# Adding the two halves of an attention output on chip, with a third turn bank and a new order on ScalarE

**Profiler page.** The page is one execution under the profiler, slowest core; times in us unless marked ns, Lnnn a source line. Parts: engine busy times, 40 slices in busy tenths (PEclk is TensorE's granted clock), DMA queues, the critical chain, the costliest instruction groups (busy, mean ns, idle before and its releaser), DMA issues.

```text
span 1612.5 us, 26493 instructions
## 1 busy us (share of the span) xinstructions
PE 1561.5 (97%) x10156; PEld 1465.6 (91%) x10156; DVE 1021.9 (63%) x1981; ACT 694.2 (43%) x1376; POOL 207.3 (13%) x360
## 2 busy tenths in 40 slices
PE   8999999999999999888899999999999999999997
PEld 8999999999999999776798899999999999888886
DVE  6645544465556544464675777766677776679865
ACT  6335555566556644242353642222322223434453
POOL 3012222110000010022001000000121212110000
PEclk9999999999999999999999999999999999999998
DMA  6153434434345356969455323332344455776442
GB/s 212 29 161 117 144 114 135 136 104 128 120 136 160 98 148 184 233 214 244 140 164 190 126 79 105 110 105 71 103 152 149 149 159 183 249 226 189 144 129 86
DMA packets 197036, 234.91 MB, mean 146 GB/s; under 512 B 23960, under 2 KB 145338, under 8 KB 196392
## 3 DMA queue, kind: packets, MB, share of 16 engines
q1 hardware_dynamic: 168928, 140.80, 30.9%
q0 software_dynamic: 27984, 92.42, 17.0%
HBM read 171.09 MB, written 62.15 MB: 145 GB/s over the span
## 4 chain that ended last, share of the span: by engine, by line
PE 86%; DVE 6%; DMA 3%; issue 3%; ACT 2%; POOL 0%; SPq 0%; DVEq 0%; ACTq 0%
PE ps L2465 24%; PE ps L2466 24%; PE ps L2467 24%; PE ps L2531 4%; PE ps L2549 3%; PE ps L2571 1%; DMA rinv_ab_a<-rinv_a_d 1%; PE ps L2572 1%; PE ps L2586 1%; PE ps L2778 1%; DMA w_raw<-in_w_out_dram 1%; PE ps L2777 1%; DVE sprob L1696 1%; DVE e_lo L2107 1%; ACT pb_hi L1199 1%
## 5 line engine op out<-in xcount | busy, mean ns | idle before, releaser
L2465 PE MATMUL ps<-h_hi,w_hi 128*128 128x384 f32 (+1 forms) x816 | 274.0, 336 | 1.4 <-DVE h_lo L1668 1.4
L2467 PE MATMUL ps<-h_hi,w_lo 128*128 128x384 f32 (+1 forms) x816 | 266.5, 327 | 0.0
L2466 PE MATMUL ps<-h_lo,w_hi 128*128 128x384 f32 (+1 forms) x816 | 266.2, 326 | 0.0
L2465 PE MATMUL ps<-t_hi,e_hi 128*128 128x272 f32 x704 | 202.7, 288 | 0.9 <-DVE silu L2122 0.9
L2466 PE MATMUL ps<-t_lo,e_hi 128*128 128x272 f32 x704 | 202.9, 288 | 0.0
L2467 PE MATMUL ps<-t_hi,e_lo 128*128 128x272 f32 x704 | 202.1, 287 | 0.0
L2465 PEld LDWEIGHTS ps<-h_hi,w_hi 128*128 128x128 f32 x816 | 153.4, 188 | 3.3 <-DVE h_lo L1668 1.6
L2465 PE MATMUL ps<-b_hi,e_hi 128*128 128x272 f32 x528 | 152.6, 289 | 2.3 <-DVE silu L2122 1.1
L2466 PEld LDWEIGHTS ps<-h_lo,w_hi 128*128 128x128 f32 x816 | 153.6, 188 | 0.5 <-issue 0.5
L2467 PEld LDWEIGHTS ps<-h_hi,w_lo 128*128 128x128 f32 x816 | 153.2, 188 | 0.0
L2466 PE MATMUL ps<-b_lo,e_hi 128*128 128x272 f32 x528 | 152.2, 288 | 0.0
(11 more groups left out here) (373 smaller groups left out, 3627.8 us busy)
## 6 DMA issues: line engine op xcount, KB each, us to landing
w_raw<-in_w_gu_dram SPq DMA_DIRECT2D x104, 256.0 KB, 3.4
w_raw<-in_w_in_dram SPq DMA_DIRECT2D x68, 256.0 KB, 3.3
zg_d<-stg POOLq DMA_DIRECT2D x28, 544.0 KB, 3.0
act_d<-act POOLq DMA_DIRECT2D x44, 272.0 KB, 2.7
s_d<-s_sum POOLq DMA_DIRECT2D x44, 256.0 KB, 3.3
f_raw<-s_d SPq DMA_DIRECT2D x44, 256.0 KB, 2.8
f_raw<-act_d SPq DMA_DIRECT2D x33, 256.0 KB, 2.9
o_d<-ost POOLq DMA_DIRECT2D x64, 128.0 KB, 2.8
```

What stands on the lines that cost most here:

```text
L2465: nc.tensor.matmul(out, l_hi, r_hi, start=start, stop=False)
L2466: nc.tensor.matmul(out, l_hi, r_lo, start=False, stop=False)
L2467: return nc.tensor.matmul(out, l_lo, r_hi, start=False, stop=stop)
```

**Starting point.**

| what | before |
|---|---|
| time, median of 3 runs (lowest to highest) | 1614.97 us (1614.87 to 1615.02) |
| the profiled execution: time, span | 1614.44 us, 1612.5 us |
| TensorE busy / VectorE / ScalarE | 1561.5 us (97%) / 1021.9 us (63%) / 694.2 us (43%) |
| stretch 200 to 400 us (window units): TensorE, VectorE busy | 197.21 us, 105.39 us |
| stretch 400 to 600 us (mostly fox units): TensorE, VectorE busy | 193.34 us, 112.40 us |
| stretch 680 to 692 us: TensorE busy, granted clock, memory traffic | 1.82 us, 0.61, 63 GB/s |
| stretch 740 to 745 us: the same | 1.46 us, 0.92, 260 GB/s |
| stretch 745 to 750 us: the same | 3.77 us, 0.50, 254 GB/s |
| stretch 765 to 770 us: the same | 1.97 us, 1.00, 264 GB/s |
| stores `o_d<-ost` | 68, of 128 KB each |
| loads `ab_a_raw`, `ab_b_raw` `<-o_d` | 4 each for either group, 512 to 576 KB each |

**Task.**

```python
h = rmsnorm(x, g_mix)
z = h @ w_in + b_in          # q, k, v of both branches, forget logits, two gates
ya = sliding_window_attention(qa, ka, va)   # 8 heads of 64, sinks, T5 bias
yb = forgetting_attention(qb, kb, vb, cumsum(log_sigmoid(f)))  # 8 heads of 64
merged = sigmoid(ga) * (ya @ w_oa) + sigmoid(gb) * (yb @ w_ob)
x = x + merged @ w_out
h = rmsnorm(x, g_ffn)
a, u = split(h @ w_gu)
y = rmsnorm(x + (silu(a) * u) @ w_down, g_final)
```

**Modification.** ScalarE now copies only rows 64 to 127 of an output from PSUM to `ost`, and VectorE adds rows 0 to 63 from PSUM to them there. `o_d`, `ost` and the raw tiles have half their size, a load of the merge is two transfers instead of four, and the addition after the load is gone. The turns of units 72 to 127 rotate over banks 4, 5 and 7 instead of 4 and 5; the turn of the sums of the window units, which uses bank 7, comes at step 129 instead of 78. On ScalarE, the hi part of a turn now comes before the hi part of a weight block, and in the last new unit the emptying of the last projection piece and the split of the turned output come before the four casts of ab_b. SyncE loads ab_b one new unit earlier, and the first gates after the sums. GpSimd waits for the split of the first group before it loads the sums of the second. The file's core:

```diff
-    o_d = nc.dram_tensor("o_d", [16, P, T], F32, kind="Internal").ap()
+    o_d = nc.dram_tensor("o_d", [16, HD, T], F32, kind="Internal").ap()
...
+                three = THREE_FROM <= u["n"] < THREE_TO
+                b = (4, 5, 7)[(g - units[THREE_FROM]["group0"]) % 3] if three else 4 + g % 2
...
-                for x in range(2):
-                    eng.dma_start(raw[64 * e:64 * e + 64, 1 - x, :, 0:w], o_v[part, e, 64 * x:64 * x + 64, :, tok0:tok0 + w]) \
-                        .then_inc(sem(f"ab_landed{g}{part}"), 16)
+                eng.dma_start(raw[64 * e:64 * e + 64, :, 0:w], o_v[part, e, :, :, tok0:tok0 + w]).then_inc(sem(f"ab_landed{g}{part}"), 16)
...
                     load_ab(0)
-                    sp.wait_ge(misc_ready, turn_index[("cache", 3, 3)] + 1)
-                    sp.wait_ge(new_lo_done, 8)
-                    load_first_gates(0)
-                    load_first_gates(1)
...
                 if s == 2:
+                    sp.wait_ge(o_ready, N_DUOS + 3)
+                    load_ab(1)
                     load_block(35)
                 if s == 3:
                     sp.wait_ge(s_ready, n_pieces)
                     sp.wait_ge(part_done, n_pieces)
-                    load_ab(1)
                     load_rinv(1)
+                    sp.wait_ge(misc_ready, turn_index[("cache", 3, 3)] + 1)
+                    sp.wait_ge(new_lo_done, 8)
+                    load_first_gates(0)
+                    load_first_gates(1)
...
             load_outputs(pool, 1, 0)
+            pool.wait_ge(sem("ab_lo"), 8)
             load_sums(pool, 1, 0)
...
-                nc.scalar.copy(ost[:, m % 2, 0:w], ps[:, out_bank(m), 0:w]).then_inc(ot_evac, 1)
+                nc.scalar.copy(ost[:, m % 2, 0:w], ps[HD:P, out_bank(m), 0:w]).then_inc(sem("ot_half"), 1)
...
                 if p is not None:
-                    evac(p)
+                    evac(p, False)
                 turned_hi_part(n)
+                if p is not None:
+                    split_after(p)
...
                     for k in range(2, 4):
                         merged_in_hi(0, 0, k)
+                evac(d + 2)
+                turned_hi(("ots", s))
+                if s == 3:
                     for k in range(4):
                         merged_in_hi(0, 1, k)
-                evac(d + 2)
-                turned_hi(("ots", s))
...
+            def outputs_sum(m):
+                w, bank = 2 * units[2 * m]["rows"], out_bank(m)
+                v.wait_ge(sem("ot_half"), m + 1)
+                nc.vector.tensor_tensor(ost[:, m % 2, 0:w], ps[0:HD, bank, 0:w], ost[:, m % 2, 0:w], ALU.add).then_inc(ot_evac, 1)
...
                 for k in ks_:
-                    nc.vector.tensor_tensor(raw[:, 1, k, 0:w], raw[:, 1, k, 0:w], raw[:, 0, k, 0:w], ALU.add).then_inc(sem("o_self"), 1)
-                for x, k in enumerate(ks_):
-                    v.wait_ge(sem("o_self"), chain[0] + x + 1)
-                    nc.vector.tensor_tensor(raw[:, 1, k, 0:w], raw[:, 1, k, 0:w], r[:, k, 0:w], ALU.mult).then_inc(sem("ab_scaled"), 1)
-                chain[0] += len(ks_)
+                    nc.vector.tensor_tensor(raw[:, k, 0:w], raw[:, k, 0:w], r[:, k, 0:w], ALU.mult).then_inc(sem("ab_scaled"), 1)
...
+                if n >= 5 and n % 2:
+                    outputs_sum((n - 5) // 2)
...
                 normalise(N_STREAM + s)
+                if s < 3:
+                    turned_lo(("cache", s + 1, 3))
+                    stage_lo(("new", s + 1))
+                turned_lo(("ots", s))
                 if s == 3:
                     merged_in_scale(0, 1, (0, 1, 2, 3))
                     for k in range(4):
                         merged_in_lo(0, 1, k)
...
-                    if g >= 2:
-                        pe.wait_ge(*emptied(g - 2))
+                    if group_before[g] is not None:
+                        pe.wait_ge(*emptied(group_before[g]))
+                    elif group_bank[g] == 7:
+                        pe.wait_ge(misc_done, turn_index[("tok", B_KB + 7, 2)] + 1)
```

More of the change, by code:

```diff
@@ L111 @@
 N_DUOS = N_STREAM // 2
+THREE_FROM, THREE_TO = N_SWA, N_SWA + 56
 def rows_of(t):
@@ L330, in build_program @@
         pa_lo = [place(f"pa_lo{m}", [P, 2, 2, P], F32R, at=PROBT + 6144 - 2048 * m) for m in range(2)]
-        ost = place("ost", [P, 2, 2 * P], at=C0)
+        ost = place("ost", [HD, 2, 2 * P], at=C0)
         rowsum_all = place("rowsum_all", [P, N_STREAM], at=N0 + 6912)
@@ L383, in build_program @@
             for part, k in enumerate(("ab_a", "ab_b")):
-                rooms[g][f"raw{part}"] = place(f"{k}_raw{g}", shapes[k], at=H0 + at[k])
+                raw_at = at[k] + 16 * ntok if (g, part) != (0, 1) else 87040
+                rooms[g][f"raw{part}"] = place(f"{k}_raw{g}", [P, 4, ntok], at=H0 + raw_at)
                 rooms[g][f"rinv{part}"] = place(f"rinv_{k}{g}", [P, 4, ntok], at=H0 + ((122624, 151808), (86016, 148224))[g][part])
@@ L530, in build_program @@
         stream_groups = units[N_STREAM - 1]["group1"]
+        group_bank, group_before, in_bank = [], [], {}
+        for u in units:
+            for g in range(u["group0"], u["group1"]):
+                three = THREE_FROM <= u["n"] < THREE_TO
+                b = (4, 5, 7)[(g - units[THREE_FROM]["group0"]) % 3] if three else 4 + g % 2
+                group_bank.append(b)
+                group_before.append(in_bank.get(b))
+                in_bank[b] = g
+        last_in_7 = in_bank[7]
         def emptied(g):
@@ L544, in build_program @@
                 turns_at[6 * i + 4 + 2 * part].append(("tok", B_KB + i, part))
-        turns_at[head_start(0) + 6].append(("rinv", 0))
+        turns_at[THREE_TO + 1].append(("rinv", 0))
         for c in range(4):
@@ L598, in group_views @@
             return [(hi[0:K, c:d, x, 0:R], lo[0:K, c:d, x, 0:R],
-                     ps[0:K, 4 + g % 2, (c - b0) * R:(d - b0) * R].rearrange("p (b r) -> p b r", r=R)) for K, c, d in spans]
+                     ps[0:K, group_bank[g], (c - b0) * R:(d - b0) * R].rearrange("p (b r) -> p b r", r=R)) for K, c, d in spans]
         def empty_groups(eng, copy, parity, u, first=0, end=5):
@@ L613, in empty_groups @@
                 if full > b0:
-                    ins = copy(probT[:, b0 * R:full * R], ps[:, 4 + g % 2, 0:(full - b0) * R])
+                    ins = copy(probT[:, b0 * R:full * R], ps[:, group_bank[g], 0:(full - b0) * R])
                 if full < b1:
                     ins = copy(probT[0:last_rows, full * R:b1 * R],
-                               ps[0:last_rows, 4 + g % 2, (full - b0) * R:(b1 - b0) * R])
+                               ps[0:last_rows, group_bank[g], (full - b0) * R:(b1 - b0) * R])
                 ins.then_inc(emptied(g)[0], 1)
@@ L1162, in square_a, with evac @@
                     .then_inc(sem("squared"), 1)
-            def evac(p):
+            def evac(p, split=True):
                 n, s = block_of(p)
@@ L1176, in evac, with split_after @@
                     .then_inc(z_evac, 1)
+                if split:
+                    split_after(p)
+            def split_after(p):
+                n, s = block_of(p)
                 if s == 2 and n + 2 < 30:
@@ L1211, in merged_in_hi @@
                 a.wait_ge(sem("ab_scaled"), 4 * (2 * g + part) + k + 1)
-                nc.scalar.copy(rooms[g][("ab_a", "ab_b")[part]][:, 0, k, 0:w], rooms[g][f"raw{part}"][:, 1, k, 0:w]) \
+                nc.scalar.copy(rooms[g][("ab_a", "ab_b")[part]][:, 0, k, 0:w], rooms[g][f"raw{part}"][:, k, 0:w]) \
                     .then_inc(sem("ab_hi"), 1)
@@ L1751, in merged_in_scale @@
                 raw, r = rooms[g][f"raw{part}"], rooms[g][f"rinv{part}"]
-                v.wait_ge(sem(f"ab_landed{g}{part}"), 96 + 32 * (g == 1 and part == 1))
+                v.wait_ge(sem(f"ab_landed{g}{part}"), 64 + 32 * (g == 1 and part == 1))
                 for k in ks_:
-                    nc.vector.tensor_tensor(raw[:, 1, k, 0:w], raw[:, 1, k, 0:w], raw[:, 0, k, 0:w], ALU.add).then_inc(sem("o_self"), 1)
-                for x, k in enumerate(ks_):
-                    v.wait_ge(sem("o_self"), chain[0] + x + 1)
-                    nc.vector.tensor_tensor(raw[:, 1, k, 0:w], raw[:, 1, k, 0:w], r[:, k, 0:w], ALU.mult).then_inc(sem("ab_scaled"), 1)
-                chain[0] += len(ks_)
+                    nc.vector.tensor_tensor(raw[:, k, 0:w], raw[:, k, 0:w], r[:, k, 0:w], ALU.mult).then_inc(sem("ab_scaled"), 1)
             def merged_in_lo(g, part, k):
@@ L1763, in merged_in_lo @@
                 v.wait_ge(sem("ab_hi"), 4 * (2 * g + part) + k + 1)
-                nc.vector.tensor_tensor(dst[:, 1, k, 0:w], rooms[g][f"raw{part}"][:, 1, k, 0:w], dst[:, 0, k, 0:w].bitcast(F32),
+                nc.vector.tensor_tensor(dst[:, 1, k, 0:w], rooms[g][f"raw{part}"][:, k, 0:w], dst[:, 0, k, 0:w].bitcast(F32),
                                         ALU.subtract).then_inc(sem("ab_lo"), 1)
@@ L1875, in _ @@
             for n in range(4):
-                v.wait_ge(sem("clf_pe"), n + 1)
```

(13 more changed lines are left out.)

**Outcome.** The kernel now needs 1.3% less time.

The changed kernel takes 1594.22 us (median of 4 runs, 1592.57 to 1595.04) against 1614.99 us for the kernel before in the same comparison: the ratio is 0.9867, with a 95% interval of 0.985 to 0.9884. The profiled execution took 1592.57 us; its span is 1590.8 us, 21.7 us less than before.

A forecast was written before the change was run, and what follows sets the result against it. TensorE was taken to bound the kernel, busy 1561.5 of 1612.5 us, so only its idle time could be won: 1615 - 9.5 (first wait) - 6 (second wait) - 2 (third bank) + 1 (additions), about 1598 us, range 1591 to 1606.

The forecast's parts named there:

- First wait: TensorE's 11.4 us idle from 678.8 us, where the merge starts: 8.5 us won, about 1 us more from the clock.
- 1 us for the clock: At the merge's start: about 1 us more won because the TensorE clock falls less.
- Second wait: From 741 to 772 us, a queue of transfers: halving the second group's two loads wins 6 us, with the clock.
- Stream: Before the new-token outputs: third bank wins 2 of 5.0 us waiting on probabilities' turns; 68 VectorE additions cost 1 us.
- The way to the other side: All 68 additions end on the path of the turns, 37 us against 17 won, about 1635 us; slower: chance 0.03.

The follow-up runs named there:

- another kernel's trace with the same low clock and single loads: The changed kernel with the turns back on two banks and ScalarE's old order in the stream; 1603.29 us, 0.992 of the kernel before.

**Why the prediction was right.**

The prediction was 1598 us with 1591 to 1606 us, and the kernel takes 1594.22 us. It named two long waits of TensorE around the merge as what the change would shorten, and they are most of the 21.7 us that the span lost: 9.7 us in the first, 7.3 us in the second. The main cause of the gain is that the two halves of the attention outputs are added before they are stored: half as much is loaded for the merge, and VectorE has no addition to make there. With the third bank and the new order of ScalarE in the stream taken out and the rest of the change kept, the kernel took 1603.29 us, 12.6 us less than the kernel before (1615.87 us in the same comparison). The new order at the merge is part of that rest, but alone in the kernel before it brought 1.6 us. The second cause, which the prediction did not price, is the new order of ScalarE in the stream: with two banks it took the kernel from 1603.29 us to 1593.39 us.

**First wait: 9.5 us forecast, 9.7 us measured.** The prediction said that the merge could start once ScalarE emptied its bank ahead of four casts of ab_b, that ab_b would have landed by then, and that 2 to 3 us of waiting for its scaling would remain; 8.5 us for this, and 1 us for the clock. The sum held, and so did its inside: the merge starts at 674.8 us, right after the bank is emptied, and TensorE then waits 2.3 us for ab_b, so that the idle time falls by 8.5 us, from 11.4 us to 0.6 and 2.3 us. The 12 matmuls of the ab_a half took 3.0 us at a clock of 1.00 instead of 4.1 us at 0.66. But the prediction put the new order on ScalarE first and the loads beside it, and the runs turn that round. With the order at the merge put back and all the rest of the change kept, the first wait was still 7.8 us shorter than before; with that order alone in the kernel before, it was 3.7 us shorter, the wait moved to ab_b (8.3 us), and the kernel took 0.9991 of its time. The order on top of the rest brings about 2 us, the earlier place of the load nothing (680.4 us against 680.0 us for the first product with ab_b). By the timelines the 7.8 us are 5.7 us because VectorE no longer waits for the transfers of ab_b, and 2.4 us because the addition ahead of the scaling is gone, less 0.3 us of a slower clock. The prediction counted VectorE's scaling and subtraction of ab_b and no addition, so that this gain is in its sum without being named. That the transfers came in time because of their smaller volume was not tested by itself: no run loaded the first group's old volume again, and with fewer loads ahead of them the sums were also issued earlier (by 4.3 us with the old order of the loads).

**Second wait: 6 us forecast, 7.3 us measured.** The reason given was that 2.1 MB less stand in a queue that moves 250 GB/s. With the second group's loads doubled to their old volume, the median landing of a w_out transfer rose from 5.7 us to 10.2 us, and the time by 5.4 us. These w_out loads are issued by SyncE, the doubled ones by GpSimd, so that what one queue loads holds up the other. The Trainium skill, on the page Trainium Kernel Development and Optimization (Key Constraints), says that transfers from the SyncE, ScalarE and GpSimd queues run on the same 16 DMA engines and interleave. The run agrees, with its 5.7 us against 10.2 us. How much of the 7.3 us is the volume is known only roughly: the trace with the loads doubled lost 5.7 us there, but with a low clock in it; against another kernel's trace with the same low clock and single loads (96.9 us) the difference is 2.3 us. So the volume is worth between 2.3 us and the 5.4 us of the medians. For the rest there are two candidates that no run tried alone: the second group's additions that are gone from VectorE, and GpSimd's later load of the sums.

**Stream: 1 us forecast, 4.6 us measured.** This is the term that was mis-sized, in three ways; the parts were taken out one after the other, the bank first, so that their prices hold in this sequence. The third bank was counted at 2 us and is worth 0.4 us. The 68 additions on VectorE were charged with 1 us and cost 3.0 us: the kernel that keeps them, with the halved copies and stores, but has the old banks and the old stream order reaches the new-token outputs at 586.6 us, against 583.6 us before. And the step of the prediction that failed is an omission: the new place of the weight block's split on ScalarE in the stream, behind the turn, had no price in the sum, though it wins 7.2 us (586.6 us to 579.4 us). The 5.0 us for which TensorE waited for the rests of the probabilities (pb_lo) were read as a shortage of banks. They were mostly a delay of the emptying: a cast of a weight block, of 1.04 us, stood ahead of the cast of the probabilities (pb_hi) that the emptying begins with, and with it moved behind, two banks are enough: the waits fell from 7.0 us to 1.2 us. This was measured with the additions in; the new order alone in the kernel before was not run. The Trainium skill, on the page PSUM — Partial Sum Buffer (Engine vs sequencer instructions), says that ScalarE's and VectorE's queues are strict FIFO. The trace agrees: with the old order the cast of the probabilities started only at 357.62 us, at the end of the weight cast of 1.04 us begun at 356.68 us.

**The way to the other side** that was named, all 68 additions on the path for 37 us, did not come about. They are 0.41 us each, 28 us in all, and with them the stream came out 3.0 us longer where nothing else made up for it.

That the total came out close is in part luck: the stream's two errors were 1.6 us and 2.0 us to the bad, and the omission 7.2 us to the good. Without the order that had no price, and without the third bank, the kernel took 1603.29 us, which is still inside the range, but 5 us above the forecast.

**What to carry to other kernels.**

When an engine waits for a buffer, look at what the engine that frees it was doing and waiting for. Twice here TensorE waited for a bank whose emptying began with ScalarE, and the causes behind were different: once a transfer that came late, which a new order could not mend, and once an unrelated cast ahead in the same queue, which a new order mended for nothing, where another buffer brought 0.4 us. Before a buffer is added against such waits, move the urgent operation to the front of its queue. And data that are stored in two halves only to be added later are best added where they are, if the adding engine has slack: 3.0 us for the additions bought some 10 to 13 us here (7.8 us in the first wait, 2.3 to 5.4 us in the second).

**What the runs showed of the hardware.**

The granted clock after one and the same wait was not fixed. Before its first product with ab_b TensorE stood for 2.2 to 2.3 us in five kernels. In the next six microseconds the mean granted clock was 1.00 in three of their traces (26 matmuls) and 0.72 in two (19 matmuls: for a part of the stretch the lower of the two levels, 1.2 GHz, instead of 2.4 GHz). Windows of TensorE: span, busy us, clock, DMA share, GB/s; the changed kernel, then the one with the doubled loads, which has the same program up to there:

```profile
680.00:686.00 6.00, 5.96 (x26) 1.00 0.38 98
```

```profile
680.20:686.20 6.00, 6.00 (x19) 0.72 0.33 90
```

What decides between the two was not tried. It may be behind a part of the spread of 2.5 us in the changed kernel's times.

A copy from PSUM took as long for 64 rows as for 128: ScalarE's copy of an output had a median of 370 ns after and 373 ns before, for the same 256 columns. So halving the rows there gave ScalarE no time back in the stream, and the additions there were a net load.
